# Moving the cut of the sequence from token 2152 to 2128 between even and odd cores

**Trace summary.** The page is one execution under the profiler, slowest core; times in us unless marked ns, Lnnn a source line. Parts: engine busy times, 40 slices in busy tenths (PEclk is TensorE's granted clock), DMA queues, the critical chain, the costliest instruction groups (busy, mean ns, idle before and its releaser), DMA issues.

```text
span 974.7 us, 17560 instructions; the slowest of 8 cores (957.3 to 974.7 us)
## 1 busy us (share of the span) xinstructions
PE 930.2 (95%) x5538; PEld 514.6 (53%) x5538; DVE 597.9 (61%) x1056; ACT 440.9 (45%) x830; POOL 171.2 (18%) x172
## 2 busy tenths in 40 slices
...
GB/s 147 235 223 1 130 1 83 48 1 1 1 1 2 155 63 44 98 162 187 137 182 62 65 70 34 34 39 45 44 45 44 45 123 241 77 1 22 166 168 147
DMA packets 36439, 82.29 MB, mean 84 GB/s; under 512 B 14491, under 2 KB 14491, under 8 KB 34419
## 3 DMA queue, kind: packets, MB, share of 16 engines
...
## 4 chain that ended last, share of the span: by engine, by line
PE 89%; DMA 3%; issue 3%; ACT 2%; DVE 2%; POOL 0%; POOLq 0%; DVEq 0%; ACTq 0%; SPq 0%
PE pf L1429 28%; PE pf L480 28%; PE pf L1589 16%; PE pf L1213 6%; PE pf L488 6%; PE pf L786 3%; DMA ring<-wall 2%; DMA ring<-xall 1%; PE pf L1065 0%; PE pf L1118 0%; PE pf L1067 0%; DVE arena_sb L1479 0%; PE pf L997 0%; PE pf L394 0%; PE pf L1022 0%
## 5 line engine op out<-in xcount | busy, mean ns | idle before, releaser
L480 PE MATMUL pf<-hT_sb,ring 128*128 128x384 bf16 (+2 forms) x1280 | 256.6, 349 | 6.4 <-DVE hT_sb L402 4.1
L480 PEld LDWEIGHTS pf<-hT_sb,ring 128*128 128x128 bf16 x1280 | 124.3, 99 | 112.9 <-issue 13.0
L1589 PE MATMUL pf<-ring,arena_sb 128*128 128x512 bf16 (+2 forms) x728 | 158.6, 373 | 0.0
L1429 PE MATMUL pf<-hT_sb,ring 128*128 128x180 bf16 (+2 forms) x864 | 143.4, 316 | 3.2 <-DVE arena_sb L1223 2.2
L4700 POOL DMA_DIRECT2D ring<-wall x51 | 27.8, 550 | 518.4 <-PE pf L480 225.3
L1589 PEld LDWEIGHTS pf<-ring,arena_sb 128*128 128x128 bf16 (+1 forms) x728 | 75.2, 105 | 77.7
L1429 PEld LDWEIGHTS pf<-hT_sb,ring 128*128 128x128 bf16 x864 | 79.0, 98 | 56.8 <-issue 4.4
L1429 PE MATMUL pf<-ring 128*128 128x512 bf16 (+2 forms) x480 | 84.3, 315 | 0.0
L480 PE MATMUL pf<-arena_sb,ring 128*128 128x512 bf16 (+2 forms) x320 | 70.8, 345 | 1.0 <-DVE U_sb L1054 0.9
L488 PE MATMUL pf<-ring,hT_sb 128*128 128x512 bf16 (+1 forms) x272 | 63.1, 379 | 0.0
L1429 PEld LDWEIGHTS pf<-ring 128*128 128x128 bf16 x480 | 43.7, 98 | 30.6 <-issue 1.6
...
## 6 DMA issues: line engine op xcount, KB each, us to landing
...
```

Source lines behind the costliest of these rows:

```text
L480: i = E.e.matmul(v, lhsT=ring[:, o:o + 128], rhs=rhs[:, c, :], start=(c == 0), stop=(c == kc - 1))
L1429: i = E.e.matmul(v, lhsT=lhs[:, c * 128:(c + 1) * 128], rhs=rhs[:, c, :], start=(first and c == 0), stop=(c == 3), skip_group_check=True)
L1589: ins = E.e.matmul(self.ps(key)[0:CH, 0:w], lhsT=self.actv[c, b][:, o:o + CH], rhs=ring[:, z:z + w], start=(c == 0), stop=(c == 21))
```

**Starting point.**

| what | us |
|---|---|
| median of 3 runs (lowest, highest) | 978.48 (973.92, 1111.26) |
| the profiled execution's own time | 976.27 |
| its span, slowest core (core 6) | 974.7 |
| spans of the even cores 0, 2, 4, 6 | 966.5, 969.0, 969.3, 974.7 |
| spans of the odd cores 1, 3, 5, 7 | 962.0, 957.6, 957.3, 959.2 |
| PE, DVE, ACT, POOL busy on core 6 | 930.2, 597.9, 440.9, 171.2 |

**Reference program.**

```python
h = rmsnorm(x, norm_mix_g)                     # x: (4, 4096, 1024)
q, f, i, g, c, b, xb, ga, gb = split(h @ w_in) # 512 x 7, then 1024 x 2
y_a = hgrn2_mixer(q, f, i, g, lb, hg_norm_g) @ w_branch_a  # state runs along the sequence
y_b = short_conv_mixer(c, b, xb, conv_w) @ w_branch_b      # causal, 3 taps
x = x + (sigmoid(ga) * y_a + sigmoid(gb) * y_b) @ w_out
h2 = rmsnorm(x, norm_ffn_g)
x = x + (silu(h2 @ w_gate) * (h2 @ w_up)) @ w_down
return rmsnorm(x, norm_final_g)
```

**Patch.** Even cores' last block becomes three tiles of 112 tokens, odd cores' four of 108; the cut moves to token 2128. The column counts of the last feed-forward pair follow (180 to 168, 204 to 216). The written-out lists of calls keep their calls but have another order and other PSUM banks in places; most of that is in the TensorE lists of both kinds of core. The head of the diff, and a piece of the even cores' TensorE list:

```diff
-BL_EVEN = [(4, 128), (4, 128), (3, 128), (3, 128), (3, 120)]
-BL_ODD = [(4, 128), (4, 128), (4, 128), (4, 102)]
+BL_EVEN = [(4, 128), (4, 128), (3, 128), (3, 128), (3, 112)]
+BL_ODD = [(4, 128), (4, 128), (4, 128), (4, 108)]
...
-            self.PQ = [((0, 0), (1, 0), 512), ((2, 0), (2, 256), 256), ((3, 0), (3, 204), 204)]
+            self.PQ = [((0, 0), (1, 0), 512), ((2, 0), (2, 256), 256), ((3, 0), (3, 216), 216)]
         else:
-            self.PQ = [((0, 0), (1, 0), 512), ((2, 0), (3, 0), 384), ((4, 0), (4, 180), 180)]
+            self.PQ = [((0, 0), (1, 0), 512), ((2, 0), (3, 0), 384), ((4, 0), (4, 168), 168)]
...
         self.pe_C(E, 4, 0, 7)
-        self.pe_X(E, 4, 0, 2)
-        self.pe_sc(E, 0, 0, 1)
-        self.pe_pm(E, 0, 0, 0)
-        self.pe_C(E, 4, 1, 3)
-        self.pe_om(E, 0, 0, 5)
...
+        self.pe_F(E, 1, 0, 0)
+        self.pe_sc(E, 0, 0, 2)
+        self.pe_pm(E, 0, 0, 3)
+        self.pe_X(E, 4, 0, 5)
+        self.pe_om(E, 0, 0, 4)
+        self.pe_C(E, 4, 1, 6)
```

More of the change, by code:

```diff
@@ L1921, in pe_even @@
[L1921 to L1926, removed]
+        self.pe_F(E, 1, 0, 0)
[4 more added lines that the diff above has]
+        self.pe_C(E, 4, 1, 6)
+        self.pe_X(E, 4, 1, 7)
+        self.pe_sc(E, 0, 1, 2)
+        self.pe_pm(E, 0, 1, 3)
+        self.pe_C(E, 4, 2, 5)
@@ new lines, in pe_even @@
+        self.pe_X(E, 4, 2, 0)
+        self.pe_om(E, 0, 1, 1)
+        self.pe_C(E, 4, 3, 6)
+        self.pe_sc(E, 0, 2, 4)
+        self.pe_pm(E, 0, 2, 7)
+        self.pe_X(E, 4, 3, 2)
+        self.pe_B(E, 4, 0, 3)
+        self.pe_Y(E, 4, 0, 5)
+        self.pe_om(E, 0, 2, 0)
+        self.pe_B(E, 4, 1, 6)
+        self.pe_Y(E, 4, 1, 1)
+        self.pe_sc(E, 0, 3, 4)
+        self.pe_pm(E, 0, 3, 2)
+        self.pe_B(E, 4, 2, 7)
+        self.pe_Y(E, 4, 2, 3)
+        self.pe_F(E, 1, 1, 0)
@@ L1927, in pe_even @@
+        self.pe_om(E, 0, 3, 5)
+        self.pe_B(E, 4, 3, 6)
+        self.pe_Y(E, 4, 3, 4)
+        self.pe_F(E, 2, 0, 2)
+        self.pe_V(E, 1, 0, 7)
+        self.pe_OT(E, 0, 0, 5)
+        self.pe_OT(E, 0, 1, 6)
+        self.pe_V(E, 1, 1, 4)
+        self.pe_V(E, 1, 2, 0)
+        self.pe_V(E, 1, 3, 1)
+        self.pe_Q(E, 1, 0, 5)
+        self.pe_G(E, 1, 0, 6)
+        self.pe_K(E, 1, 0, 7)
         self.pe_Q(E, 1, 1, 4)
-        self.pe_F(E, 2, 0, 2)
-        self.pe_K(E, 1, 0, 1)
         self.pe_G(E, 1, 1, 0)
@@ L1986, in pe_even @@
+        self.pe_Q(E, 2, 0, 4)
+        self.pe_G(E, 2, 0, 2)
+        self.pe_Q(E, 2, 1, 3)
+        self.pe_G(E, 2, 1, 5)
+        self.pe_K(E, 2, 0, 6)
+        self.pe_K(E, 2, 1, 7)
+        self.pe_Q(E, 2, 2, 2)
+        self.pe_G(E, 2, 2, 6)
+        self.pe_Q(E, 2, 3, 5)
+        self.pe_GA(E, 1, 0, 0, 0, 7)
+        self.pe_K(E, 2, 2, 6)
+        self.pe_K(E, 2, 3, 4)
         self.pe_WA(E, 1, 0, 0, 0, 3)
+        self.pe_GA(E, 1, 0, 0, 1, 2)
+        self.pe_sc(E, 2, 0, 6)
         self.pe_pm(E, 2, 0, 5)
-        self.pe_sc(E, 2, 0, 4)
@@ L2019, in pe_even @@
[L2019 to L2028, removed]
+        self.pe_WA(E, 1, 0, 0, 1, 4)
+        self.pe_om(E, 2, 0, 7)
+        self.pe_GA(E, 1, 0, 1, 0, 2)
+        self.pe_sc(E, 2, 1, 6)
+        self.pe_pm(E, 2, 1, 3)
@@ new lines, in pe_even @@
+        self.pe_WA(E, 1, 0, 1, 0, 4)
+        self.pe_GA(E, 1, 0, 1, 1, 0)
+        self.pe_WA(E, 1, 0, 1, 1, 1)
+        self.pe_om(E, 2, 1, 5)
+        self.pe_GA(E, 1, 0, 2, 0, 7)
+        self.pe_sc(E, 2, 2, 6)
+        self.pe_pm(E, 2, 2, 3)
+        self.pe_WA(E, 1, 0, 2, 0, 2)
+        self.pe_GA(E, 1, 0, 2, 1, 0)
+        self.pe_om(E, 2, 2, 4)
+        self.pe_WA(E, 1, 0, 2, 1, 5)
+        self.pe_GA(E, 1, 0, 3, 0, 7)
+        self.pe_WA(E, 1, 0, 3, 0, 1)
+        self.pe_GA(E, 1, 0, 3, 1, 6)
@@ new lines, in pe_even @@
+        self.pe_WA(E, 1, 0, 3, 1, 2)
+        self.pe_F(E, 3, 1, 4)
+        self.pe_OT(E, 2, 0, 3)
+        self.pe_OT(E, 2, 1, 0)
+        self.pe_V(E, 3, 0, 7)
+        self.pe_V(E, 3, 1, 1)
+        self.pe_V(E, 3, 2, 6)
+        self.pe_Q(E, 3, 0, 2)
+        self.pe_G(E, 3, 0, 3)
+        self.pe_Q(E, 3, 1, 0)
+        self.pe_K(E, 3, 0, 7)
+        self.pe_G(E, 3, 1, 4)
+        self.pe_K(E, 3, 1, 5)
+        self.pe_Q(E, 3, 2, 1)
+        self.pe_G(E, 3, 2, 6)
+        self.pe_Q(E, 3, 3, 3)
@@ L2029, in pe_even @@
+        self.pe_GA(E, 2, 0, 0, 0, 7)
+        self.pe_K(E, 3, 2, 4)
+        self.pe_K(E, 3, 3, 5)
+        self.pe_WA(E, 2, 0, 0, 0, 6)
+        self.pe_GA(E, 2, 0, 0, 1, 2)
+        self.pe_F(E, 4, 0, 0)
+        self.pe_sc(E, 3, 0, 4)
+        self.pe_pm(E, 3, 0, 3)
         self.pe_WA(E, 2, 0, 0, 1, 2)
[L2030 to L2033, removed]
+        self.pe_GA(E, 2, 0, 1, 0, 5)
+        self.pe_om(E, 3, 0, 7)
@@ L2034, in pe_even @@
         self.pe_sc(E, 3, 1, 6)
[L2035 to L2044, removed]
+        self.pe_pm(E, 3, 1, 4)
+        self.pe_WA(E, 2, 0, 1, 0, 3)
+        self.pe_GA(E, 2, 0, 1, 1, 0)
+        self.pe_om(E, 3, 1, 1)
@@ L2045, in pe_even @@
+        self.pe_WA(E, 2, 0, 1, 1, 2)
+        self.pe_GA(E, 2, 0, 2, 0, 6)
+        self.pe_sc(E, 3, 2, 7)
+        self.pe_pm(E, 3, 2, 4)
+        self.pe_WA(E, 2, 0, 2, 0, 5)
         self.pe_GA(E, 2, 0, 2, 1, 0)
-        self.pe_WA(E, 2, 0, 2, 1, 2)
-        self.pe_GA(E, 2, 0, 3, 0, 3)
-        self.pe_om(E, 3, 2, 6)
+        self.pe_WA(E, 2, 0, 2, 1, 6)
+        self.pe_GA(E, 2, 0, 3, 0, 1)
         self.pe_WA(E, 2, 0, 3, 0, 7)
-        self.pe_GA(E, 2, 0, 3, 1, 1)
-        self.pe_WA(E, 2, 0, 3, 1, 5)
@@ L2052, in pe_even @@
-        self.pe_V(E, 4, 0, 0)
         self.pe_F(E, 4, 1, 2)
+        self.pe_om(E, 3, 2, 5)
+        self.pe_GA(E, 2, 0, 3, 1, 0)
+        self.pe_WA(E, 2, 0, 3, 1, 4)
+        self.pe_V(E, 4, 0, 5)
         self.pe_V(E, 4, 1, 4)
+        self.pe_V(E, 4, 2, 5)
         self.pe_OT(E, 3, 0, 6)
         self.pe_OT(E, 3, 1, 1)
-        self.pe_V(E, 4, 2, 7)
-        self.pe_Q(E, 4, 0, 5)
+        self.pe_Q(E, 4, 0, 7)
         self.pe_G(E, 4, 0, 0)
         self.pe_Q(E, 4, 1, 6)
-        self.pe_G(E, 4, 1, 4)
+        self.pe_G(E, 4, 1, 1)
@@ L2105, in pe_even @@
-        self.pe_WA(E, 4, 0, 2, 0, 7)
-        self.pe_GA(E, 4, 0, 2, 1, 0)
-        self.pe_WA(E, 4, 0, 2, 1, 6)
[L2108 to L2113, removed]
+        self.pe_Q(E, 4, 2, 4)
+        self.pe_G(E, 4, 2, 5)
+        self.pe_Q(E, 4, 3, 0)
+        self.pe_GA(E, 3, 0, 0, 0, 1)
+        self.pe_K(E, 4, 2, 2)
@@ new lines, in pe_even @@
+        self.pe_K(E, 4, 3, 3)
+        self.pe_WA(E, 3, 0, 0, 0, 5)
+        self.pe_GA(E, 3, 0, 0, 1, 7)
+        self.pe_WA(E, 3, 0, 0, 1, 6)
+        self.pe_GA(E, 3, 0, 1, 0, 4)
+        self.pe_sc(E, 4, 0, 2)
+        self.pe_pm(E, 4, 0, 0)
+        self.pe_sc(E, 4, 1, 3)
+        self.pe_pm(E, 4, 1, 1)
+        self.pe_WA(E, 3, 0, 1, 0, 7)
+        self.pe_om(E, 4, 0, 5)
+        self.pe_GA(E, 3, 0, 1, 1, 4)
+        self.pe_WA(E, 3, 0, 1, 1, 2)
+        self.pe_GA(E, 3, 0, 2, 0, 6)
+        self.pe_sc(E, 4, 2, 0)
@@ new lines, in pe_even @@
+        self.pe_pm(E, 4, 2, 3)
+        self.pe_WA(E, 3, 0, 2, 0, 5)
+        self.pe_GA(E, 3, 0, 2, 1, 4)
+        self.pe_om(E, 4, 1, 6)
+        self.pe_WA(E, 3, 0, 2, 1, 7)
+        self.pe_GA(E, 3, 0, 3, 0, 2)
+        self.pe_WA(E, 3, 0, 3, 0, 4)
+        self.pe_om(E, 4, 2, 1)
+        self.pe_GA(E, 3, 0, 3, 1, 0)
+        self.pe_WA(E, 3, 0, 3, 1, 6)
+        self.pe_GA(E, 4, 0, 0, 0, 5)
+        self.pe_GA(E, 4, 0, 0, 1, 7)
+        self.pe_GA(E, 4, 0, 1, 0, 4)
+        self.pe_GA(E, 4, 0, 1, 1, 6)
@@ new lines, in pe_even @@
+        self.pe_OT(E, 4, 0, 2)
+        self.pe_GA(E, 4, 0, 2, 0, 3)
+        self.pe_OT(E, 4, 1, 0)
+        self.pe_GA(E, 4, 0, 2, 1, 1)
+        self.pe_WA(E, 4, 0, 0, 0, 5)
+        self.pe_WA(E, 4, 0, 0, 1, 7)
+        self.pe_WA(E, 4, 0, 1, 0, 2)
+        self.pe_WA(E, 4, 0, 1, 1, 4)
+        self.pe_WA(E, 4, 0, 2, 0, 0)
+        self.pe_WA(E, 4, 0, 2, 1, 6)
+        self.pe_GA(E, 4, 0, 3, 0, 3)
+        self.pe_WA(E, 4, 0, 3, 0, 1)
+        self.pe_GA(E, 4, 0, 3, 1, 5)
+        self.pe_WA(E, 4, 0, 3, 1, 7)
@@ L2114, in pe_even @@
+        self.pe_GA(E, 0, 1, 0, 0, 2)
+        self.pe_WA(E, 0, 1, 0, 0, 4)
         self.pe_GA(E, 0, 1, 0, 1, 0)
         self.pe_WA(E, 0, 1, 0, 1, 6)
[L2116 to L2121, removed]
+        self.pe_GA(E, 0, 1, 1, 0, 3)
+        self.pe_WA(E, 0, 1, 1, 0, 1)
+        self.pe_GA(E, 0, 1, 1, 1, 5)
+        self.pe_WA(E, 0, 1, 1, 1, 7)
@@ new lines, in pe_even @@
+        self.pe_WA(E, 1, 1, 0, 0, 3)
+        self.pe_D(E, 0, 0, 4)
+        self.pe_D(E, 0, 1, 0)
+        self.pe_GA(E, 1, 1, 0, 1, 6)
+        self.pe_WA(E, 1, 1, 0, 1, 1)
+        self.pe_GA(E, 1, 1, 1, 0, 5)
+        self.pe_D(E, 1, 0, 7)
+        self.pe_WA(E, 1, 1, 1, 0, 2)
+        self.pe_GA(E, 1, 1, 1, 1, 3)
+        self.pe_D(E, 1, 1, 4)
+        self.pe_WA(E, 1, 1, 1, 1, 0)
+        self.pe_GA(E, 1, 1, 2, 0, 6)
+        self.pe_WA(E, 1, 1, 2, 0, 1)
+        self.pe_D(E, 2, 0, 5)
+        self.pe_GA(E, 1, 1, 2, 1, 7)
```

(308 more changed lines are left out.)

624 lines of the change are left out of this document (203 added, 421 removed).

**Outcome.** Change in run time: -0.49%.

The changed kernel takes 970.8 us (median of 9 runs) against 974.63 us for the kernel before in the same rounds; the ratio is 0.9951, 95% interval 0.9938 to 0.9965 (the two medians alone give 0.9961). By the ratio that is 0.5% faster: within 2%, and clear of the measurement's uncertainty. Runs in which one die's clock was lower are left out of the comparisons here.

A forecast was written before the change was run, and what follows sets the result against it. TensorE was taken to bound both kinds of core, even cores ending last. Core 6 falling to 968 us and core 1 rising to 968.4, plus 1.6 us beyond the span and a little for the latest core, gave 971 us, range 965 to 978.

The forecast's parts named there:

- the even cores set the end: End of the run: even cores end last, core 6 12.7 us behind the slowest odd core, so moving 24 tokens acts on the path.
- the two kinds come out level: Ends of both kinds of core: core 6 falls from 974.7 to 968 us, core 1 rises from 962.0 to 968.4.
- nothing was put down for the new order of calls: Reordered lists of calls on both kinds of core: no time counted, since the other engines have room.
- The way to a slower time that the prediction named: Odd cores' reordered TensorE list: four new waits of 3.5 us put core 1 at 982, the run at about 984 us.
- 24 tokens on the even cores: Even cores' matmuls over the last block's tokens: 24 or 12 columns fewer, together 6.7 us less.
- 24 tokens on the odd cores: Odd cores' matmuls at 408 and 204 columns: gain about as much time as the even cores' 6.7 us loss.
- the shorter pass: Odd cores' pass over the first tokens, 24 fewer: worth only some 0.3 us.

**Why the prediction was right, and which of its steps were not.**

**The main cause.** The kernel before ended with its even cores, 12.4 us after the odd ones (973.0 against 960.6, means of the last core over 25 runs). The change made the even cores 8.7 us earlier and the odd cores 8.8 us later, so the odd cores became the last, in all 8 runs, at 969.2 us. The gain is the distance from the old last core to the new one, 973.0 - 969.2 = 3.8 us, and not the 8.7 us that the even cores gained. Two kernels show it: with the change on the even cores alone the kernel took 965.25 us, 0.9896 of before; with it on the odd cores alone it took 974.8 us, 1.0004 of before. The prediction had this picture (the even cores set the end, tokens go to cores with slack), its 971 us met the measured 970.8, and 0.8% forecast stands against 0.5% measured. It also had the two kinds come out level, so that nothing more could be had from moving tokens. That failed: the odd cores ended 3.8 us after the even ones (969.2 against 965.4). With the new order, half the move would bring the last core to about 967 us; that is an estimate, from the means of the last core at the old cut (even 968.8, odd 963.7) and at the new one, and no run has that cut.

**The step that failed: nothing was put down for the new order of calls.** With the new order (and its PSUM banks) and the old cut the even cores ended 4.6 us earlier (966.2 against 970.9), as much as moving the tokens did, and the kernel ran at 0.9959 of before. In the stretch from 100 to 300 us TensorE's idle time fell from 4.2 to 0.7 us, since waits of 1.1 to 1.4 us for ScalarE's evictions were gone; from 300 to 600 us it fell by another 2.6. That is 6.1 us against 4.6 us of span: over whole traces TensorE was also busy 1.3 us longer (926.0 on core 0 before, 927.2 on core 2 with the new order) and idle 0.4 us longer after 800 us. Whether the calls' order or the banks did it was not tested. On the odd cores the same order cost 1.9 us (961.1 against 959.2); 1.3 us of it is one new wait, for a ScalarE copy of a transposed tile. The way to a slower time that the prediction named was new waits on the odd cores, four of 3.5 us, 14 us in all; they came, but at 1.9 (and its 3.5 us were themselves two waits, the longer of 2.3 us).

**The term that was mis-sized: 24 tokens on the even cores.** The prediction set 6.7 us of shorter matmuls equal to 6.7 us of span. The matmuls did shrink by that: the forms whose columns are the last block's tokens were busy for 122.4 us at 360 and 180 columns, and for 115.4 at 336 and 168 with the tile sizes alone changed, 7.0 us less. But the spans fell by only 4.1 us, with the old order (970.9 to 966.8) and with the new one (966.2 to 962.2). TensorE idled about 2.5 us more between 100 and 800 us; 1.2 us of that lies in the feed-forward stretch from 600 to 800 us, which had no idle time with 180 columns and has 1.2 us with 168, under either order. It is eight pauses of 0.15 us before one form of the 168-column matmuls, with none before the same form at 180. On one core (core 4 of the changed kernel) the profile names VectorE's sums as releasers, for 0.4 of the 1.2 us, so that VectorE is the cause is likely and not shown. The rest, some 1.4 us, lies from 300 to 600 us, and no single wait was found for it. Of 7.0 us, 2.5 lost leave 4.5, close to the 4.1 measured.

**The term that held: 24 tokens on the odd cores.** Forecast 6.4 us (6.7 of matmuls, less 0.3 for the shorter pass); measured 7.4 us with the old order (959.2 to 966.6) and 6.9 with the new one (961.1 to 968.0). With the old order the matmuls grew by 6.5 us on core 5 (forms of 408 and 204 columns busy for 135.8 us, of 432 and 216 for 142.3), and idle time from 500 to 600 us by some 0.3 us. On these cores TensorE was busy for all of the 200 us from 600 to 800 us, before and after, and the longer matmuls there were paid in full. With the new order they grew by only 4.6 us on core 7 (136.4 to 141.0), where the clock no longer fell to 0.50 near 575 us, and by 6.1 us on core 5 (to 142.5), where it still did; idle time from 500 to 600 us rose by 0.7 us, and the rest of the 6.9 us was not traced.

**Why the time was met all the same.** In part by luck. On the even cores two errors had opposite signs: 4.6 us of order not counted, 2.6 us of tokens counted too much. But the even cores no longer set the time: the odd cores do, and for them tokens and order sum to 959.2 + 7.4 + 1.9 = 968.5 (968.0 measured), against 968.4 forecast. That forecast left out 1.0 us of tokens and 1.9 of order, and started from one profiled core at 962.0 us, 2.8 above the mean of its kind: the two errors cancel, which nobody had reckoned with. The gain in per cent came out smaller than forecast because the 0.8% was taken from a median of 978.5 us over three runs of the kernel before; over nine runs it was 974.6.

**Why the two halves don't add up.** With the new tile sizes alone the kernel took 0.9962 of the time before, with the new order alone 0.9959, with both 0.9951. On each kind of core the halves do add, within half a us: even cores -4.1 and -4.6, together -8.7; odd cores +7.4 and +1.9, together +8.8. But the time is the later of the two kinds. The order alone leaves the even cores last at 968.8, the sizes alone leave both kinds at about 969, and both together leave the odd cores last at 969.2. Whichever half comes second gains almost nothing.

The column price behind these sums agrees with the Trainium skill, TensorE: Matmul & The Clock Gate, section Step-by-step: what each phase is for, by which a matmul streams one column per cycle of the array; an estimate by that is 10 ns for 24 columns at 2.4 GHz, and the trace agrees with 316 to 306 ns and 336 to 346 ns. That price is of the matmul alone, and not of the core's end.
